# Query projection, gMLP's u half and both gates computed among the index scores' matmuls and kept in DRAM

**Profile.** One profiled execution on the slowest core, in us unless ns is written; L12 is line 12 of the kernel. 1 busy time (PEld: TensorE's weight loads), 2 busy tenths in 40 slices (PEclk: granted clock), 3 DMA queues, 4 the chain that ended last, 5 costly groups with the idle time before them and its releaser, 6 DMA issues.

```text
span 3843.2 us, 51224 instructions; the slowest of 8 cores (3803.4 to 3843.2 us)
## 1 busy us (share of the span) xinstructions
PE 3037.5 (79%) x17572; PEld 1530.7 (40%) x17808; DVE 1482.2 (39%) x2430; ACT 1154.6 (30%) x2070; POOL 167.0 (4%) x152
## 2 busy tenths in 40 slices
PE   4878676670388888888894449999779999999996
PEld 2443222220155555555542224444334444444442
DVE  3552889999444444444204311111131121111204
ACT  3551676780155554445411100000021000000001
POOL 0000000000000000000000000000000001000000
PEclk9897798895699999999996779999889999999998
DMA  7331000000111111111363276553773556466543
GB/s 195 142 83 21 1 1 1 1 1 0 17 18 18 18 18 18 18 21 23 78 101 53 44 88 85 62 74 44 117 124 44 77 77 79 69 86 86 77 66 110
DMA packets 262215, 216.54 MB, mean 56 GB/s; under 512 B 9936, under 2 KB 251600, under 8 KB 256080
## 3 DMA queue, kind: packets, MB, share of 16 engines
q0 software_dynamic: 250304, 156.08, 30.5%
q1 hardware_dynamic: 11664, 57.17, 4.7%
HBM read 360.92 MB, written 8.39 MB: 96 GB/s over the span
## 4 chain that ended last, share of the span: by engine, by line
PE 61%; DVE 22%; issue 8%; DMA 4%; ACT 3%; DVEq 1%; another core or an unknown queue 1%; POOL 0%; ACTq 0%; SPq 0%; POOLq 0%
PE ps L99 55%; DVE arena L866 11%; DMA arena<-w_in 3%; PE ps L513 3%; DVE arena L908 2%; ACT arena L718 2%; PE ps L498 1%; DVE arena L870 1%; PE ps L373 1%; DVE arena L868 1%; DMA arena<-w_out 1%; DVE arena L853 1%; DMA arena<-x_all 1%; DVE arena L849 1%
## 5 line engine op out<-in xcount | busy, mean ns | idle before, releaser
L99 PE MATMUL ps<-arena 128*128 128x512 bf16 (+1 forms) x10669 | 2269.2, 371 | 154.5 <-DMA arena<-w_in 95.8
L99 PEld LDWEIGHTS ps<-arena 128*128 128x128 bf16 x10880 | 1053.8, 99 | 1355.3 <-issue 278.7
L866 DVE TENSOR_SCALAR_CACHE_REDUCE arena<-arena 128x512 bf16<-128x512 f32 (+7 forms) x160 | 418.0, 2612 | 21.0 <-DVE arena L860 1.5
L678 ACT ACTIVATE arena<-ps,arena 128x512 bf16<-128x512 f32 x576 | 339.8, 728 | 25.0 <-DVE arena L843 21.7
L718 ACT ACTIVATE arena<-ps 128x512 bf16<-128x512 f32 x576 | 314.7, 596 | 82.1 <-PE ps L498 68.2
L513 PE MATMUL ps<-arena 128*128 128x129 bf16 x2304 | 225.9, 220 | 105.9 <-DVE arena L908 102.8
L769 ACT ACTIVATE arena<-ps 128x512 f32<-128x512 f32 x88 | 52.5, 597 | 800.2 <-PE ps L99 800.2
L908 DVE TENSOR_TENSOR arena<-arena 128x512 bf16<-128x512 bf16 x576 | 240.4, 423 | 135.2 <-ACT arena L718 66.1
L998 DVE TENSOR_TENSOR arena<-ps,arena 128x512 bf16<-128x512 f32 x88 | 60.9, 692 | 550.4 <-PE ps L99 550.4
L446 PE MATMUL ps<-arena 128*128 128x512 bf16 x576 | 225.9, 392 | 44.6 <-ACT arena L678 43.1
L429 PE MATMUL ps<-arena 128*128 128x512 bf16 x551 | 219.5, 400 | 15.7 <-DVE arena L833 10.8
(11 more groups left out here) (129 smaller groups left out, 1557.0 us busy)
## 6 DMA issues: line engine op xcount, KB each, us to landing
arena<-x_all SPq DMA_DIRECT2D x32, 1024.0 KB, 4.8
arena<-w_in POOLq DMA_DIRECT2D x15, 2048.0 KB, 15.6
arena<-w_in POOLq DMA_DIRECT2D x24, 1024.0 KB, 24.4
arena<-w_ff_gate POOLq DMA_DIRECT2D x22, 1024.0 KB, 11.6
arena<-w_ff_up POOLq DMA_DIRECT2D x22, 1024.0 KB, 16.4
arena<-w_ff_down POOLq DMA_DIRECT2D x12, 1536.0 KB, 19.4
arena<-w_oa POOLq DMA_DIRECT2D x8, 1024.0 KB, 12.7
arena<-w_ob POOLq DMA_DIRECT2D x8, 1024.0 KB, 20.1
```

The source lines that it names most:

```text
L99: last = pe.matmul(out, lhsT=lhsT(kc), rhs=rhs(kc), start=kc == 0, stop=kc == n - 1)
L678: act.activation(out=Rs[N % 4], in_=ps[N % 4][:, :], func=AF.Relu, scale=absw[i % 2][:, h:h + 1]).then_inc(a_R, 1)
L866: dve.tensor_scalar(out=Mtm[:, 0:nk], in0=sc[:, 0:nk], scalar1=mid[:, c], scalar2=0.0, op0=ALU.is_gt, op1=ALU.add, accum_out=cnt[:, cc]).t ...
```

**Starting point.**

- median of 3 runs: 3846.33 us (3843.16 to 3855.51)
- profiled execution: 3844.31 us, span of its slowest core 3843.2 us
- busy: PE, DVE, ACT: 3037.5 us (79%), 1482.2 us (39%), 1154.6 us (30%)
- granted TensorE clock, by core: 0.914 to 0.923
- chain that ended last: PE 61%, DVE 22%, issue 8%, DMA 4%, ACT 3%
- PE busy in 480 to 1000 us (scores and searches): 279.94 of 520 us, clock 0.80; DVE 475.15, ACT 299.37
- PE busy in 1000 to 1650 us (attention): 527.78 of 650 us, clock 0.96
- PE busy in 2000 to 2250 us (v, spatial mixing): 107.12 of 250 us, clock 0.71
- PE busy in 2250 to 2500 us (gated merge): 236.59 of 250 us, clock 0.97

**Task.**

```python
xn = rms_norm(x, g1)
proj = xn @ w_in          # columns: u, v (gMLP), q, c_kv, q_idx, k_idx, w_idx, gates a and b
# branch A
u, v = split(gelu(z_a))
y_a = u * (spatial_mix(layer_norm(v)) + b_s)
# branch B: index scores, top 256 keys per query, attention over the latents
score = sum_h w_idx[h] * relu(q_idx[h] @ k_idx.T)     # 16 heads
sel = top_k(where(admissible, score, -inf), 256)
y_b = softmax((q @ w_uk) @ c_kv[sel]) @ c_kv[sel] @ w_uv   # 16 heads of 128
# merge, then the feed-forward block
mixed = sigmoid(gate_a) * (y_a @ w_oa) + sigmoid(gate_b) * (y_b @ w_ob)
h = x + mixed @ w_out
out = rms_norm(h + (silu(hn @ w_g) * (hn @ w_u)) @ w_d, g)     # hn = rms_norm(h)
```

**Patch.** The 128 units of 16 matmuls (32 of q, 32 of u, 64 of the gates) are emitted by a function that is called between the score stage's matmuls: up to 97 units, in proportion, over its 576 items, and the other 31 during the last threshold search. Logits use three PSUM banks and the mask transposes one, where they had four and two; the units use the two banks that this frees. ScalarE evicts each unit (copy, gelu or sigmoid) into one of four bounce buffers, from which it is stored in DRAM. The latents cT are stored in DRAM too, to free their SBUF for the units' weights, and are read back ahead of the attention. Attention reads q from DRAM, the gMLP reads u at its start, the merge reads gate tiles four units ahead. The copy of a block's score out of PSUM comes two items later than before.

```diff
+    NU, NI = 128, items_before(8)
+    FILL_COLS = [C_Q + k * 512 for k in range(4)] + [C_U + k * 512 for k in range(4)] + [C_GA + k * 512 for k in range(4)] + [C_GB + k * 512 for k in range(4)]
+    NU_SC = 97
+    def fill_mms(N):
+        return (N + 1) * NU_SC * 16 // NI
...
+        for u in range(NU):                                   # SyncE's queue
+            if u == NU_SC + 3:
+                sp.wait_ge(p_S, NI)
+                sp.wait_ge(v_M, 7)
+                sp.wait_ge(d_cs, 16)
+                sp.dma_start(out=cT, in_=c_d).then_inc(d_ct, 16)
+            sp.wait_ge(a_fe, u + 1)
+            sp.dma_start(out=fill_dram(u), in_=(bounceb if u < 64 else bounce)[u % 4]).then_inc(d_fe[u % 4], 16)
...
+        for k in range(16):                                   # GpSimd's queue
+            if k >= 2:
+                pool.wait_ge(p_fl, 8 * (k - 1))
+            pool.dma_start(out=WF[k % 2], in_=win[:, :, FILL_COLS[k]:FILL_COLS[k] + 512]).then_inc(d_WF[k % 2], 16)
...
+        def fill(upto):                                       # TensorE
+            while filled.n < upto:
+                u, kc = divmod(filled.n, 16)
+                if kc == 0:
+                    if u % 8 == 0:
+                        pe.wait_ge(d_WF[u // 8 % 2], 16 * (u // 16 + 1))
+                    if u >= 2:
+                        pe.wait_ge(a_fe, u - 1)
+                c, th = u // 2 % 4, u % 2
+                mm = pe.matmul(ps[3 + 4 * (u % 2)][:, :], lhsT=WF[u // 8 % 2][:, kc, c * 128:(c + 1) * 128],
+                               rhs=xnT[:, kc, th * 512:(th + 1) * 512], start=kc == 0, stop=kc == 15)
+                if kc == 15:
+                    mm.then_inc(p_fl, 1)
+                filled.up()
         def logits(i, n):
-            if N >= 4:
-                pe.wait_ge(a_R, N - 3)
-            pe.matmul(ps[N % 4][:, :], lhsT=qx[:, h // 2, i * 128:(i + 1) * 128],
+            if N >= 3:
+                pe.wait_ge(a_R, N - 2)
+            pe.matmul(ps[N % 3][:, :], lhsT=qx[:, h // 2, i * 128:(i + 1) * 128],
...
         def scores(i):
                 if n + 2 < ni:
                     logits(i, n + 2)
+                fill(fill_mms(N))
                 seg = segs_before(i) + sg
...
             if i < 7:
                 scores(i + 1)
+            else:
+                fill(16 * NU)
             mask_transposes(i)
...
+        def evict_fill(upto):                                 # ScalarE
+            while evicted.n < upto:
+                u = evicted.n
+                act.wait_ge(p_fl, u + 1)
+                if u >= 4:
+                    act.wait_ge(d_fe[u % 4], 16 * (u // 4))
+                if u < 32:
+                    act.copy(out=bounceb[u % 4], in_=ps[3 + 4 * (u % 2)][:, :]).then_inc(a_fe, 1)
+                elif u < 64:
+                    act.activation(out=bounceb[u % 4], in_=ps[3 + 4 * (u % 2)][:, :], func=AF.Gelu_apprx_tanh).then_inc(a_fe, 1)
+                else:
+                    act.activation(out=bounce[u % 4], in_=ps[3 + 4 * (u % 2)][:, :], func=AF.Sigmoid).then_inc(a_fe, 1)
+                evicted.up()
...
-                act.activation(out=Rs[N % 4], in_=ps[N % 4][:, :], func=AF.Relu, scale=absw[i % 2][:, h:h + 1]).then_inc(a_R, 1)
+                act.activation(out=Rs[N % 4], in_=ps[N % 3][:, :], func=AF.Relu, scale=absw[i % 2][:, h:h + 1]).then_inc(a_R, 1)
+                if sg and h == 1:
+                    score_copy(i, sg - 1)
+                evict_fill(fill_mms(N - 1) // 16)
...
-            mm_k(ps[b0 + 2][:, :], lambda kc: WM[2][pn % 2][:, kc, cs], lambda kc: xnT[:, kc, tsl], 16).then_inc(p_mx, 1)
-            mm_k(ps[b0 + 3][:, :], lambda kc: WM[3][pn % 2][:, kc, cs], lambda kc: xnT[:, kc, tsl], 16).then_inc(p_mx, 1)
             mm_k(ps[b0][:, :], lambda kc: WM[0][pn % 2][:, kc, cs], lambda kc: yaT[:, kc, tsl], 16).then_inc(p_mx, 1)
             mm_k(ps[b0 + 1][:, :], lambda kc: WM[1][pn % 2][:, kc, cs], lambda kc: ybT[:, kc, tsl], 16).then_inc(p_mx, 1)
```

More of the change, by code:

```diff
@@ L62, in build_program @@
     w_fd = din("w_ff_down", [DFF, 2048])
+    c_d = nc.dram_tensor("c_s", [128, 4, 4096], BF16).ap()
+    q_d = nc.dram_tensor("q_s", [16, 128, 1024], BF16).ap()
+    u_d = nc.dram_tensor("u_s", [16, 128, 1024], BF16).ap()
+    g_d = nc.dram_tensor("g_s", [32, 128, 1024], F32).ap()
     out_d = nc.dram_tensor("out", [1024, 2048], F32, kind="ExternalOutput").ap()
@@ L124, in build_program @@
     wsc3 = wsc.rearrange("p (a b) -> p a b", a=8)
-    cT = V(0, [4, 4096], BF16)
+    cT0 = V(0, [4, 4096], BF16)
+    xnT = V(32 * KB, [16, 1024], BF16)
+    kx = V(80 * KB, [4096], BF16)
+    Wk = V(96 * KB, [16, 640], BF16)
+    kvg = V(116 * KB, [512], F32)
+    cn = [V(118 * KB + s * KB, [512], BF16) for s in range(2)]
     xg = [V(120 * KB + s * 16 * KB, [16, 512], BF16) for s in range(2)]
-    Wk = V(64 * KB, [16, 640], BF16)
-    kvg = V(84 * KB, [512], F32)
-    cn = [V(86 * KB + s * KB, [512], BF16) for s in range(2)]
     xn = [V(152 * KB + s * 4 * KB, [2048], BF16) for s in range(2)]
-    kx = V(96 * KB, [4096], BF16)
-    qx = V(104 * KB, [8, 1024], BF16)
+    g1 = V(160 * KB, [2048], F32)
+    xt = [V(a * KB, [2048], F32) for a in (64, 72, 88, 168, 176, 184)]
+    NXT = len(xt)
     sqj = V(192 * KB, [2048], BF16)
[L135 to L142, removed]
+    Wp = [V(a * KB, [16, 512], BF16) for a in (64, 160)]
+    Wwi = V(176 * KB, [16, 16], BF16)
+    qx = V(180 * KB, [8, 1024], BF16)
+    WF = [V(s * 16 * KB, [16, 512], BF16) for s in range(2)]
+    score = [V(a * KB, [4096], F32) for a in (64, 96)]
+    kxB = V(88 * KB, [4096], BF16)
+    bounce = [V(112 * KB + s * 2 * KB, [512], F32) for s in range(4)]
+    bounceb = [V(112 * KB + s * 2 * KB, [512], BF16) for s in range(4)]
     MT = V(120 * KB, [144, 128], BF16)
@@ L149, in build_program @@
     sgnh = [V(178 * KB + 128 + s * 64, [16], F32) for s in range(2)]
-    kxB = V(180 * KB, [4096], BF16)
-    ybT = V(64 * KB, [16, 1024], BF16)
+    ybT = V(0, [16, 1024], BF16)
+    cT = V(64 * KB, [4, 4096], BF16)
     KT = V(96 * KB, [2, 4096], BF16)
-    Wq = V(112 * KB, [16, 256], BF16)
+    qT = [V(112 * KB + s * 4 * KB, [2, 1024], BF16) for s in range(2)]
     Vaug = V(156 * KB, [32, 2, 129], BF16)
[L156 to L162, removed]
+    Es = [V((173 + s) * KB, [512], BF16) for s in range(3)]
+    PTs = [V((176 + s) * KB, [512], BF16) for s in range(3)]
+    Ons = [V(179 * KB + s * 256, [128], BF16) for s in range(2)]
+    wuk_s = [V((188 + 2 * s) * KB, [4, 256], BF16) for s in range(2)]
+    wuv_s = [V((192 + 2 * s) * KB, [4, 256], BF16) for s in range(2)]
     yaT = V(96 * KB, [16, 1024], BF16)
@@ L170, in build_program @@
     bsb = V(188 * KB, [16, 128], F32)
[L171 to L176, removed]
+    WA = [V((64 + 16 * s) * KB, [16, 512], BF16) for s in range(2)]
+    mixT = V(64 * KB, [16, 1024], BF16)
+    WM = [[V(128 * KB + (2 * k + s) * 8 * KB, [16, 256], BF16) for s in range(2)] for k in range(2)]
+    gaf = [V((176 + 2 * s) * KB, [512], F32) for s in range(4)]
+    gbf = [V((184 + 2 * s) * KB, [512], F32) for s in range(4)]
     hT = V(96 * KB, [8, 2048], F32)
@@ L180, in build_program @@
     xs = [V(192 * KB + s * 2 * KB, [512], F32) for s in range(2)]
-    g2 = V(64 * KB, [2048], F32)
-    xn2 = [V(72 * KB + s * 4 * KB, [2048], BF16) for s in range(2)]
-    sqj3 = V(80 * KB, [2048], F32)
+    g2 = V(0, [2048], F32)
+    xn2 = [V(8 * KB + s * 4 * KB, [2048], BF16) for s in range(2)]
+    sqj3 = V(16 * KB, [2048], F32)
     hnT = V(32 * KB, [16, 1024], BF16)
-    actT = V(0, [12, 1024], BF16)
+    actT = V(64 * KB, [12, 1024], BF16)
     WG = [V(160 * KB + s * 8 * KB, [16, 256], BF16) for s in range(2)]
@@ L189, in build_program @@
     sgf = [V(192 * KB + s * 2 * KB, [512], F32) for s in range(2)]
-    WD = [V(64 * KB + s * 12 * KB, [12, 512], BF16) for s in range(2)]
-    gf = V(88 * KB, [2048], F32)
+    WD = [V(s * 12 * KB, [12, 512], BF16) for s in range(2)]
+    gf = V(24 * KB, [2048], F32)
     sqjF = V(160 * KB, [2048], F32)
@@ L214, in build_program @@
     p_sv, v_sv, v_ya = sem("p_sv"), sem("v_sv"), sem("v_ya")
-    d_WM = [sems("d_WM%d" % k, 2) for k in range(4)]
-    p_mx, a_sg, v_mx = sem("p_mx"), sem("a_sg"), sem("v_mx")
+    d_WM = [sems("d_WM%d" % k, 2) for k in range(2)]
+    p_mx, v_mx = sem("p_mx"), sem("v_mx")
     d_WO, d_xs, d_g2 = sems("d_WO", 2), sems("d_xs", 2), sem("d_g2")
@@ L249, in build_program @@
     for hg in range(8):
-        for e in range(36):
+        for e in range(32):
             if e % 2 == 0:
@@ L260, in build_program, with fill_dram @@
                 pj_free.append((a_yb, ny))
+    NU, NI = 128, items_before(8)
[3 more added lines that the diff above has]
+        return (N + 1) * NU_SC * 16 // NI
+    def fill_dram(u):
+        p, c, th = u // 8, u // 2 % 4, u % 2
+        tsl = slice(th * 512, (th + 1) * 512)
+        if p < 4:
+            return q_d[p * 4 + c, :, tsl]
+        if p < 8:
+            return u_d[(p - 4) * 4 + c, :, tsl]
```

(177 more changed lines are left out.)

24 lines of the change are left out of this document (9 added, 15 removed).

**Predicted.** TensorE's score matmuls and VectorE's threshold searches were taken to bound the index-score stage, with TensorE its bound after the change. 3846 - 466 removed + 112 given back = 3492 us; predicted 3495 us, range 3430 to 3580.

**After the run.** The edit saved 9.8% of the run time.

The changed kernel took 3468.53 and 3470.51 us, 0.9016 of the time before (95% interval 0.8979 to 0.9052): 378 us less. Executions in which the cores of one die ran at a lower clock (here two more, 3564.14 and 3885.52 us) are left out, here and in all the experiments.

The account below looks back on a forecast made before the run.

Parts of the forecast that it names:

- 466 us removed from the other stages: Outside the score stage: 436 us of moved matmuls and 30 us of weight waits go, about 466 us removed.
- TensorE then becomes the bound of the stage, 1.0 us an item: Score stage: 2.7 moved matmuls per item make 4.7 x 0.213 = 1.0 us of TensorE; searches 0 to 6 hide behind scores.
- The last search takes 31 units for nothing: Last threshold search, 114 us: TensorE's wait there takes the other 31 units, 106 us, at no cost.
- 730 us against 618, 112 given back: Score stage: 590 us of items, 25 of transposes and the 114 us last search make about 730 against 618.
- 436 us leave the later stages: Later TensorE-bound stages: 2048 matmuls at 0.213 us leave, 109 us in attention, 109 of u, 218 of gates.
- The wait for the first query weights and half of the wait for the merge's first weights go, 30 us: Weight waits before attention and merge: of 68.3 us waited for w_in, 30 us counted as removed.
- It ends slower if the moved matmuls and the relu follow one another: Score items: fill and relu in a row make 1.83 us an item, 1054 us instead of 590, time 3956; slower 0.03.

**Why the prediction was right.**

**Main cause.** 2048 matmuls (128 units of 16), 444 us of TensorE when run in one block, left stages that TensorE bounds and went into the score stage, where TensorE had been waiting for VectorE's threshold searches (230.6 us) and for ScalarE's relu within each item (0.58 us an item, for two matmuls that need 0.43). That stage grew by only 98.6 us (631.6 to 730.2 from first logits to last mask), while attention lost 104.5 us, u and v 113.3 and the merge 214.0. With 15 of the 16 matmuls of each unit left out and all else kept the stage took 632.8 us again, so what was given back comes with these matmuls. With all units put behind the last score the kernel took 3716 us instead of 3469: only what lies under a wait is free.

**Sizes of the sum.** I forecast 466 us removed from the other stages and 112 us given back in the score stage, 354 us less, and put the time at 3495 us; it became 3469. By the table of stages 457 us were removed (104.5 + 113.3 + 214.0, and 25.5 between the last mask and the first attention score) and 98.6 given back, 359 us less. The two misses, 9 and 13 us, go opposite ways, and that they nearly cancel is luck. The 15 us by which the first logits came earlier stood in no term of mine.

- *TensorE then becomes the bound of the stage, 1.0 us an item.* Right: items took 0.87 and 1.07 us, as they hold two or three moved matmuls, and TensorE was busy 597 of 614 us. The wait for masks fell from 230.6 to 4.5 us, and VectorE now waits 107.4 us for scores. With half of the units the stage was still bound by the searches (97.6 us of waits for masks, and no longer than without units).
- *The last search takes 31 units for nothing.* Right: TensorE was busy 115.8 of 128 us there, against 7.3 of 142, and at the end still waited 2.9 us for the mask.
- *730 us against 618, 112 given back.* Measured 730.2 against 631.6: 98.6. The stage after was right; the one before was too short, as I took its start for 385 us (369.8 in the trace).
- *436 us leave the later stages.* Right within a few per cent. The merge lost 214.0 us (I had 218 for the gates, whose first two units, 7 us, lie in the row above). Attention lost 104.5; seven of its eight groups lie in this row, whose 448 query matmuls at 0.217 us are 97. The row of u lost 113.3: 7 for those two gate units, 7.8 less wait for the merge's first weights, 9 more wait for the weights of v, and so about 108 for u (I had 109).
- *The wait for the first query weights and half of the wait for the merge's first weights go, 30 us.* Wrong in size: it was about 14. The wait for the first query weights, 15.7 us, is gone. The merge's fell only from 45.3 to 37.5 us, though half as many weights are needed. And the waits for weights between attention and merge grew from 7.3 to 16.3 us, 12.2 of them for the third load of v's weights, which took 25 us to land, in part beside the 4 MB of u that are read back. At the merge the kernel asks for both weight buffers and eight gate tiles at once, and the DMA engines are then busy at 90% or more. Busy tenths of the DMA engines and issues of the changed kernel in 2060 to 2125 us, 40 slices (KB each, median us to landing), and PE's waits for weights in 1810 to 2115 us:

```profile
DMA  0000000000189999999999999999999976320620
...
arena<-g_s SPq DMA_DIRECT2D x10, 256.0 KB, 6.7
arena<-w_oa POOLq DMA_DIRECT2D x2, 1024.0 KB, 27.3
arena<-w_ob POOLq DMA_DIRECT2D x2, 1024.0 KB, 34.6
```

```profile
PE ps L103 <- DMA arena<-w_ob: 37.5, 1, 37.5
PE ps L103 <- DMA arena<-w_in: 16.3, 2, 12.2
```

  That the second buffer's load is what delays the first, and what delays the weights of v, was not tried.
- *It ends slower if the moved matmuls and the relu follow one another.* They did not: TensorE waited 4.2 us for relus in the whole stage. The logits of an item are made two items ahead, so the relu runs under the moved matmuls.

**Where the rest of the gain went.** 64 of the 128 units were free: with only q and u moved the stage took 680.0 us to the first attention score, with no unit matmuls 679.4. The gates' 64 units, 222 us of matmuls, filled what was left and lengthened the stage by 96 us. They still paid, as the merge lost 214 us.

**What stays open.** About 15 us of the 374 between the two traces lie ahead of the first logits. The cores differ there by up to 30 us over all the kernels (345.8 to 375.7 us), so I do not credit them to the change. The one bank of the mask transposes makes TensorE wait 15.2 us, against 1.6 before; how much of that is in the 98.6 us given back was not separated, as with the unit matmuls left out the searches cover it.

**What to carry to other kernels.**

In this kernel the following held, and it can be tried elsewhere. Work that depends on nothing late can be moved from a stage its engine bounds into one where that engine waits, and it is free up to the free time there; beyond that it costs its own time, which is still no loss as long as it leaves another bound stage. Count the free time from matmuls times the distance of matmuls in a stream, not from the page's busy share, and spread the work between the dependent steps rather than in one lump: with each block's units in one lump behind its scores the stage took 93 us longer.

**What I had not expected of the hardware.**

- The busy share hid free time. The kernel before shows TensorE busy for 349 of 497 us in the scores, but its 1152 score matmuls need 1152 x 0.217 = 250 us in a stream at full clock (the stage's was 0.86, and 0.99 once filled). Each is shown with 0.38 to 0.44 us; in a stream the next starts 0.21 us after it, and by itself it counts in full. The sum of busy time fell from 3037.5 to 2944.7 us though the same matmuls are done.
- With all units in one block behind the scores, their 2048 matmuls of 512 columns, each with its own weight load, took 444 us at a granted clock of 1.00 (2.4 GHz), 0.217 us each. The Trainium skill, "TensorE: Matmul & The Clock Gate", section "Back-to-back issue gap", gives about 216 ns for an isolated gap of this size and about 131 ns for a stream of weight loads and matmuls; this block is such a stream, so the trace agrees with the first figure and not with the second, and the measurement decides.
- Gelu and sigmoid evictions between relus cost ScalarE two table loads in the whole stage, of 1283 ns each:

```profile
L744 ACT ACT_TABLE_LOAD x1 | 1.3, 1283 | 1.0 <-PE ps L488 1.0
L746 ACT ACT_TABLE_LOAD x1 | 1.3, 1283 | 0.8 <-PE ps L488 0.8
```

  L744 is the gelu, L746 the sigmoid; 32 and 64 evictions with relus and copies in between needed no other. The Trainium skill, "ScalarE: Activation LUTs", section "Table sets: the hidden batching unit", says that cheap functions such as relu and copy are in every table set; the trace agrees.
- In the last search of the kernel before, TensorE was busy 7 of 142 us and its granted clock was 0.51 (the lower level, 1.2 GHz, nearly throughout); with units in it the clock was 0.94.
